# A ring of weight slabs with 7 slots in place of 13

**Profile.** How to read it: one execution, slowest core, us unless ns; L and a number is a source line. 1 busy time by engine, 2 the same in 40 slices (tenths; PEclk the granted TensorE clock), 3 DMA queues, 4 the chain that set the end, 5 groups by cost and what they waited for, 6 DMA issues and landing times.

```text
span 825.6 us, 10414 instructions; the slowest of 8 cores (820.3 to 825.6 us)
## 1 busy us (share of the span) xinstructions
PE 590.8 (72%) x4527; PEld 346.1 (42%) x4527; DVE 64.8 (8%) x180; ACT 75.8 (9%) x178; POOL 67.1 (8%) x177
## 2 busy tenths in 40 slices
PE   4898877899999666666666666666666666666566
PEld 3575444454554443333333333333333333333333
DVE  2514100000200000000000000000000000000000
ACT  2001122031222000000010000000000000000000
POOL 4101000120000000000011101111101110000000
PEclk9989999999999999999999999999999999999999
DMA  8999999999999999999999999999999999999992
GB/s 246 329 339 336 331 334 339 335 333 335 336 328 335 322 340 342 331 342 331 339 336 334 340 335 333 339 340 334 337 335 339 336 341 330 337 331 341 334 279 76
DMA packets 40219, 268.55 MB, mean 325 GB/s; under 512 B 5859, under 2 KB 6957, under 8 KB 8301
## 3 DMA queue, kind: packets, MB, share of 16 engines
q1 hardware_dynamic: 38202, 264.99, 96.0%
q0 software_dynamic: 736, 2.36, 0.9%
q10 hardware_dynamic: 1236, 0.53, 0.2%
HBM read 267.20 MB, written 0.65 MB: 324 GB/s over the span
## 4 chain that ended last, share of the span: by engine, by line
DMA 75%; PE 22%; DVE 2%; issue 0%; SPq 0%; ACT 0%; DVEq 0%
DMA raw<-in_slabs 75%; PE ps L907 21%; PE ps L1076 0%; SPq L349 0%; PE ps L1152 0%; DVE rstd_x L693 0%; DVE rstd_kv L693 0%; PE ps L1188 0%; DVE c_t L753 0%; DVE norm_a L683 0%; DVE norm_b L683 0%; PE ps L1123 0%; PE ps L1118 0%; DVE rstd_kv L683 0%; ACT norm_b L476 0%
## 5 line engine op out<-in xcount | busy, mean ns | idle before, releaser
L907 PE MATMUL ps<-raw,h 128*42 128x256 f32 x1408 | 171.3, 384 | 98.3 <-DMA raw<-in_slabs 97.1
L907 PEld LDWEIGHTS ps<-raw,h 128*42 128x42 f32 x1408 | 98.8, 118 | 164.3 <-issue 82.6
L907 PE MATMUL ps<-raw,h_own 128*42 128x256 f32 (+1 forms) x1024 | 119.9, 382 | 13.7 <-DMA raw<-in_slabs 13.3
L907 PE MATMUL ps<-raw,hid 128*42 128x256 f32 x704 | 86.0, 386 | 51.4 <-DMA raw<-in_slabs 51.4
L907 PEld LDWEIGHTS ps<-raw,h_own 128*42 128x42 f32 (+1 forms) x1024 | 63.7, 119 | 60.2 <-issue 21.2
L907 PEld LDWEIGHTS ps<-raw,hid 128*42 128x42 f32 x704 | 49.7, 119 | 86.3 <-issue 65.1
L473 ACT ACTIVATE z_sb<-ps,rstd_rows 106x256 f32<-106x256 f32 (+1 forms) x38 | 18.0, 474 | 329.4 <-PE ps L907 329.4
L907 PE MATMUL ps<-h,raw 128*128 128x264 f32 (+1 forms) x160 | 37.6, 422 | 11.4 <-DMA raw<-in_slabs 11.4
L907 PE MATMUL ps<-raw,o_heads 128*42 128x256 f32 x256 | 30.9, 381 | 19.6 <-DMA raw<-in_slabs 19.6
L907 PE MATMUL ps<-raw,merged 128*42 128x256 f32 x256 | 30.9, 381 | 16.4 <-DMA raw<-in_slabs 16.4
L907 PEld LDWEIGHTS ps<-h,raw 128*128 128x128 f32 (+1 forms) x160 | 29.5, 200 | 17.9 <-DMA raw<-in_slabs 11.3
(11 more groups left out here) (193 smaller groups left out, 322.2 us busy)
## 6 DMA issues: line engine op xcount, KB each, us to landing
raw<-in_slabs SPq DMA_DIRECT2D x248, 1024.0 KB, 34.2
xT<-in_x_all SPq DMA_DIRECT2D x4, 528.0 KB, 12.4
raw<-in_slabs SPq DMA_DIRECT2D x4, 256.0 KB, 30.5
raw<-in_slabs SPq DMA_DIRECT2D x1, 512.0 KB, 26.8
cst<-in_consts SPq DMA_DIRECT2D x1, 418.0 KB, 15.0
x<-in_x_tok SPq DMA_DIRECT2D x2, 168.0 KB
out_y<-x ACTq DMA_DIRECT2D x2, 84.0 KB
out_y<-x SPq DMA_DIRECT2D x2, 84.0 KB
```

Of the source, the lines that this page charges most:

```text
L907: return nc.tensor.matmul(out, lhs, rhs, start=start, stop=stop, skip_group_check=True)
```

**Old kernel.**

| what | value |
|---|---|
| time, median of 3 | 820.44 us |
| the profiled execution | 827.35 us; its span on the slowest core 825.6 us |
| PE busy | 590.8 us (72%) |
| PE weight loads busy | 346.1 us (42%) |
| VectorE, ScalarE, GpSimd busy | 64.8, 75.8, 67.1 us |
| HBM read over the span | 267.20 MB |
| SyncE's waits for TensorE before a slab's issue (L349) | 400.1 us in 185 waits |
| spans of the 8 cores | 820.3 to 825.6 us |

**Computes.**

```python
D_MODEL, SEQ, DEC_BATCH, DEC_SEQ, D_FF, DEPTH = 2048, 256, 8, 8, 5632, 1

def trunk_layer(x, pos0, attend, pool_buf, conv_buf, ...):
    h = rmsnorm(x, norm_attn_g)
    z = h @ w_in                                  # q, c_kv, k_rope, u_pool, z_gate
    q, c_kv, k_rope, u_pool, z_gate = jnp.split(z, SPLITS, axis=-1)
    ...
    o_attn = attend(q_nope, q_rope, c_kv, k_rope, w_uk, w_uv).reshape(B, S, N_HEADS * V_DIM)
    o_pool, new_pool = pool_mix(u_pool, pool_buf, pos0, w_pool_group, pool_scale)
    gates = jax.nn.sigmoid(z_gate.reshape(B, S, N_BRANCHES, D_MODEL) + b_gates)
    merged = gates[:, :, 0] * (o_attn @ w_attn_out) + gates[:, :, 1] * (o_pool @ w_pool_out)
    x = x + merged @ w_o
    f, new_conv = conv_ffn(rmsnorm(x, norm_ffn_g), conv_buf, w_up, conv_w, conv_b, w_down)
    x = x + f
    return x, c_kv, k_rope, new_pool, new_conv
```

**Change tried.** The ring has 7 slots instead of 13. Slab g now waits for slab g - 7 to be used, and goes into slot g % 7. The masks and the pooling history, which SyncE issues behind slab `RING`, come behind slab 7 instead of 13. The other six tiles of 1 MB aren't allocated, and all tiles behind them lie at lower addresses.

```diff
-RING = 13
+RING = 7
```

**After the run.** Change in run time: +0.48%.

With 7 slots the kernel takes 824.71 us (median of 4 runs, 823.16 to 826.10) against 820.51 us before. The ratio is 1.0048, with a 95% interval of 1.0030 to 1.0066: slower, by about 4 us.

What follows compares the result with a forecast made beforehand. The prediction took the kernel as bound by its stream of weights where the ring acts. It summed 0 to 2 us lost and nothing gained, as 820.4 + 0.9 = 821.3 us, range 819.8 to 825.0.

Steps and rivals of the forecast that it cites:

- The thin place: Early, around 50 to 80 us, while TensorE forms h and the latents and gives slots back slowly; 0 to 2 us lost.
- 1 us at 80 us: At the end of the rope keys, 79.7 us: next slab issued at 79.8, so about 1 us of transfer lost.
- half a us near 50: Around 50 us, where the third ckv slab ends and 2 slabs remain in flight: perhaps half a us lost.
- the overlap that it counted: At 79.8 us: start of some 2 us for the next slab, with queued slabs landing until about 81 us; about 1 us lost.
- schedule of landings: By 79.7 us 14 slabs are used; the 21 that seven slots allow land by about 81 us, 3.1 us each.
- way to end slower, at 826 us: Engines drift apart and some run dry with 1 to 2 slabs queued, 50 to 80 us; 5 us lost early; slower: 0.37.
- Its second half: Engines run dry again at every pause of TensorE, a little more lost later, within the 826 us case.
- 11 slabs are in flight and the other 2 landed or in use: Kernel before, 13 slots: from a median landing time of 34 us and 3.1 us a slab.
- the step that 7 slots leave 5 in flight: Seven slots less about 2 landed or in use leave about 5 in flight, some 15 us of stock.

**Why the prediction was half right.**

What was right:

- The kernel is bound by its stream of weights, and fewer slots cost time only where that stream runs dry. With 10 slots in place of 13 the DMA engines stay busy early on (a mean share of 0.999 from 50 to 90 us), and the kernel takes 820.36 us against 820.40.
- The thin place is early, while TensorE forms the normed input h and the key latents, and not in the attention or the feed-forward. With the 7-slot wait on slabs 7 to 29 alone the kernel took 824.61 us, all of the loss; with it on the slabs from 30 on alone, 820.17 us.
- A loss there is not caught up, since the DMA engines are busy later: a mean share of 0.999 to 1.000 over the eight cores from 300 to 780 us, with either ring.

What was wrong is the size. The prediction put the loss at 0.9 us and the time at 821.3 us, and thought no change beyond 0.2% the likeliest; measured are 824.71 against 820.51 us, 4.2 us more. Its own terms, 1 us at 80 us and half a us near 50, add up to 1.5 us and not to 0.9. The time lies inside the stated range of 819.8 to 825.0, 0.3 us below its upper end: the width of the range held it, not the sum. The step that failed is the price of a dip, by the overlap that it counted:

- The prediction estimated that a new transfer needs some 2 us to start, and let this time pass under the last slab still in flight, as if that one kept all 16 engines busy until it landed. So it charged only the 1 us that the lead didn't cover at 80 us, half a us near 50, and nothing at 63 us.
- Its schedule of landings (21 slabs by 81 us, one in 3.1 us) was near: it puts the last queued slab's landing at 53.1, 65.5 and 81 us, and on the slowest core with 7 slots it landed at 53.2, 64.9 and 83.2. (The ends of the three long products, read as 50.0, 62.8 and 79.7 us, were 50.10, 62.89 and 79.84; nothing hangs on that.)
- The overlap was not there. On that core the next slab was issued at 50.2 us, 3.0 us before the previous one landed (that was issued at 36.7 us and took 16.5 us); at 63.0 us, 1.9 us before (55.5 + 9.4); at 81.6 us, 1.6 us before (72.2 + 11.0). Had the 16 engines gone straight on, the new slab would have landed 3.1 us behind the previous one, after 6.1, 5.0 and 4.7 us. It took 7.5, 6.5 and 6.0 us: 1.4, 1.5 and 1.3 us more. These are one core's figures; over the eight cores the engines idled 0.8 us around the first place (50 to 58 us), 1.2 us around the second (61 to 68) and 1.1 us around the third (79 to 86), and 3.5 us from 50 to 90 us together.
- So the dip at 63 us, for which the prediction charged nothing, cost as much as the others. There the DMA share fell to 0.57 from 62 to 64 us and to 0.63 from 64 to 66 on the slowest core.

Two things make up a dip, and the third one shows them apart. The slab in flight landed at 83.2 us, but the rate had fallen to 197 GB/s from 80.5 to 81 us and to 16 GB/s from 81 to 81.5, before the next slab was issued at 81.6: most of the engines had ended their part of the slab and stood idle while a few went on. And after the issue the rate stayed at 98 GB/s or less until 84.0 us, so the start took 2.4 us, in part of which the engines counted as busy and moved little (a share of 1.01 at 98 GB/s from 83.0 to 83.5 us). Both lie inside time for which the prediction counted full speed, or a start hidden behind it. How the loss divides between the two over all dips isn't measured here. The Trainium skill says in "DMA: Bandwidth & Descriptors", section "Why a DMA increments its semaphore by 16 and not by 1", that a DMA runs on up to 16 engines that finish independently; the shares between 0 and 1 while one slab was on its way, 0.49 and 0.11 from 80.5 to 81.5 us, agree.

The prediction's way to end slower, at 826 us, was that the engines drift apart and run dry while one or two slabs are queued. That was the nearer one for 50 to 90 us. Its second half, the same at every later pause of TensorE, wasn't borne out: with 7 slots the share from 300 to 780 us was 1.00 on the eight cores.

The main cause of the outcome, then: between 50 and 90 us TensorE gives slots back late, because it works on two slabs of the key latents and one of the rope keys, which multiply by all 264 tokens, and waits for the norms. With 7 slots, some 6 slabs have landed by then and little more than the end of one is in flight, three times; with 13 slots 6 to 8 slabs were in flight at the same places. With 7 slots the 16 DMA engines therefore stand idle for 3.5 us of these 40, averaged over the cores. The spans grew by as much: averaged over cores and executions they are 819.3 us with 7 slots (4 executions), 820.0 us with the 7-slot wait on slabs 7 to 29 alone (9), and 815.75 us with 13 slots (32).

**What to carry to other kernels.**

In a kernel bound by a stream, size the ring by the worst pause of the consumer, not by its mean: slots needed are the landed backlog there plus several still in flight. Here 6 to 7 slots held landed slabs at the worst places. With 7 slots little more than one slab was in flight there, and the loss was 4 us; with 8 slots there was again only one at the last place on some cores, and about 1 us was left; with 10 slots three to five were in flight, and nothing was lost. A transfer still in flight doesn't mean that the engines are busy: near its end most of them have nothing to do, so issue the next one well before. Read the landing times by stretches: a place where they fall to two or three times a slab's 3.1 us is where the queue runs out, though the share of DMA over the whole span moves by less than one per cent. And where a single profile shows a gain in a stretch that the change can't touch, look first at that execution's own time; a second profile of the kernel before settled it here.

**What the runs showed of the hardware.**

With 13 slots, SyncE could not put them all in flight. These are the issues of slabs from 300 to 780 us with 13 slots (duration in ns, minimum, median and maximum) and their landing times:

```profile
L349 SPq DMA_DIRECT2D raw<-in_slabs x151: 432/2639/9124, 299.9 to 771.4; - x151
DMA to landing us min/median/max: 31.7/34.0/38.9
```

And with 10 slots:

```profile
L349 SPq DMA_DIRECT2D raw<-in_slabs x153: 327/328/328, 299.8 to 774.6; - x153
DMA to landing us min/median/max: 27.8/29.1/34.0
```

From 300 to 780 us an issue takes 0.33 us with 10, 8 or 7 slots, but 2.6 us in the median with 13, near the 3.1 us of a slab. It looks as if the queue then accepts a new transfer of 1 MB only when one has gone through. By 34.0 / 3.1, an estimate, it holds about 11 slabs, the one being issued included. So one reading of the kernel before in the prediction, that 11 slabs are in flight and the other 2 landed or in use, wasn't sound in its second part: a slot may have been free and waited for room in the queue. From it came the step that 7 slots leave 5 in flight. With 7 slots a slab of this stretch took 19.8 us to land in the median, so by 19.8 / 3.1 between 6 and 7 were in flight. TensorE is busy for about 2.0 us of each 3.1 (308 of 480 us in the stretch), so it holds under one on average. The long issues cost no time, since the stream was full: the kernel took 820.36 us with 10 slots and 820.40 with 13.
